# A diffusion layer's kernel: 64 modulation tiles summed on VectorE beside the input projections

## The chip, the cores and the metric

One Trainium2 chip, one core. The metric is device time in microseconds (us), of which the median of several executions is given; a profile shows one execution.

## What is computed

One layer of a hybrid diffusion backbone, all in float32: D = 2048 channels, 512 latent rows, 256 context rows. The part that matters here:

```python
sc_l = silu(c)                                   # one vector of 2048
sc_c = silu(c_ctx)
mod_l = split(sc_l @ w_mod + b_mod, 6)           # w_mod: 2048 x (6 * 2048)
mod_c = split(sc_c @ w_mod + b_mod, 6)
hl = layernorm(x) * (1 + mod_l[1]) + mod_l[0]
hc = layernorm(ctx) * (1 + mod_c[1]) + mod_c[0]
fl, al, gl, ql, kl, vl = split_groups(hl @ w_in + b_in)      # w_in: 2048 x 4608
kc, vc = (hc @ w_in[:, OFF_K:] + b_in[OFF_K:]) split in two
x = ln_affine(ALPHA * x + mod_l[2] * mix(fl, al, gl, ql, kl, vl, kc, vc) @ w_out)
h = layernorm(x) * (1 + mod_l[4]) + mod_l[3]
out = ln_affine(ALPHA * x + mod_l[5] * moe(h))
```

The modulation is a product of one vector per stream with a 100 MB matrix. Parts 0 and 1 are needed for both streams and ahead of the input projection (hl, hc); parts 2 to 5 are needed for the latent stream alone, and only behind the mixer.

## The kernel before

Every engine has its own instruction list, written out by hand; semaphores order them. The input weights are 36 tiles (each a [128 x 2048] block of 1 MB: 16 blocks of 128 rows by 128 output channels). The modulation weights are 96 tiles of 1 MB, tile n = 16 i + k holding rows 128k to 128k+127 of part i, 2048 columns wide.

**Stage one** (until about 104 us) works through modulation tiles 0 to 31 (parts 0 and 1) as loads bring them, in a ring of six slots of 1 MB (slots 0 to 5, load function at line 425, wait and issue at lines 427 and 428). `mod_tile` (line 552) multiplies a tile's four column quarters at four column positions of the array, with 32 stationary columns that repeat the two vectors, and sums over k in a PSUM bank. When 16 tiles are in, ScalarE copies the bank to a row buffer (`mod_row_out`, line 939), TensorE transposes it in four products (`mod_turn`, line 563), ScalarE copies the columns into `mods` (`mod_cols_out`, line 944) and POOL adds the bias (`mod_bias`, line 1578).

**Stage two** (about 112 to 680 us) is the 36 input tiles, in the order v (tiles 0 to 7), k (8 to 15), a (16 to 19), g (20 to 23), f (24 to 27), q (28 to 35), the list PHASES. A tile n lies in ring slot 0 or 3 by turns. ScalarE rounds it to a high part (`in_high`, line 967), VectorE makes the low part in place (`in_low`, line 1186), and TensorE (`in_tile`, line 593) multiplies high by high, high by low and low by high for 16 blocks: 48 products of 512 columns with the latent rows (line 605), in v and k 48 more of 256 columns with the context rows (line 607). ScalarE then empties the bank. The high and low parts have two buffers by parity, so a tile's load may start when the tile two before it has been multiplied.

Beside tiles 0 to 31 TensorE runs two modulation tiles each (tiles 32 to 95, parts 2 to 5; slots 1, 2, 4, 5), behind the input tile's products, in the loop that begins at line 626. The transposes of parts 2 to 5 stand behind tiles 8, 16, 24 and 32. SyncE's queue issues, in loops of two input tiles, w_in, w_mod, w_mod, w_in, w_mod, w_mod (lines 437 to 450); each issue first waits until its slot has been used, and the queue goes on to the next only then.

VectorE in stage two, tile by tile (loop over n at about line 1218): `in_low(n+1)`; for n under 8 the value additions of tile n (lines 1222 and 1223), which wait for TensorE's transposes of it (line 616); from n = 24 on 12 taps of the convolution (line 1210), of 124 in all. POOL meanwhile sends each head's values to memory (line 1601), rotates the keys of tiles 8 to 15 and the queries of tiles 28 to 35 (three operations, lines 1610, 1611, 1613, behind four copies of ScalarE, line 1000), and sends the keys (line 1620).

**Behind stage two** come the convolution's sums (line 643), the Fourier maps, the attention, the output projection and a mixture of experts whose 88 MB x 3 of weights are loaded by routing; SyncE loads what these need after the input tiles.

Of the kernel before, what the change touches and what calls it, by code (L numbers as in the profile page):

```python
# [18 lines left out]
ALU = mybir.AluOpType  # L19
# [3 lines left out]
P = 128  # L23
# [46 lines left out]
def build(nc, consts, dfts, params, x, ctx_in, w_mod, w_in, b_v, w_fourier, w_pw, w_out, ln_a, ln_f,  # L70
          w_r, w_gate, w_up, w_down, out):
    stack = ExitStack()
    with stack:
# [96 lines left out]
        mod_row = [wr.rearrange("p k n -> p (k n)")[:, 0:S] if i != 1 else at(167, S) for i in range(6)]  # L170
# [225 lines left out]
        MOD_IT, IN_IT = 16, 18  # L396
        N_TILES = 2 * IN_IT
        filled = lambda s: (N_MOD01 - s + 5) // 6
# [7 lines left out]
        wo_fills = [filled(s) + (IN_IT if s % 3 == 0 else MOD_IT) for s in range(6)]  # L406
# [5 lines left out]
        def _(sp):  # L412
# [24 lines left out]
            j0 = 0  # L437
            for _, tile0, n_it in PHASES:
                n_mod = min(n_it, MOD_IT - j0)
                with sp.Fori(0, n_mod) as j:  # L440
                    for s in range(6):
                        if s % 3 == 0:
                            src = w_in[bass.ds(j * 2 + (tile0 + s // 3), 1), :, :]
                        else:
                            src = w_mod[bass.ds(j * 4 + (N_MOD01 + 4 * j0 + s - 1 - s // 3), 1), :, :]
                        load(s, src.rearrange("o p n -> p (o n)"), j + (j0 + filled(s) + 1))
                for j in range(n_mod, n_it):
                    for u in range(2):
                        load(3 * u, w_in[tile0 + 2 * j + u], j0 + j + filled(3 * u) + 1)
                j0 += n_it  # L450
# [91 lines left out]
        def _(pe):  # L542
# [9 lines left out]
            def mod_tile(s, n):  # L552

                i, k = divmod(n, KD)
                if k == 0 and i >= 2:
                    pe.wait_ge(mod_col_ready, i - 1)
                take(s)
                for q in range(4):
                    mm = nc.tensor.matmul(bank[4 + i % 2][32 * q:32 * q + 32, :], cond[:, k, :], ring_row[:, s, q * S:(q + 1) * S],  # L559
                                          start=(k == 0), stop=(k == KD - 1), tile_position=(0, 32 * q))  # L560
                mm.then_inc(ring_used[s], 1)

            def mod_turn(i):

                pe.wait_ge(mod_row_ready, i + 1)
                for q in range(4):
                    mm = nc.tensor.transpose(bank[4 + i % 2][:, q * P:(q + 1) * P], mod_row[i][:, q * P:(q + 1) * P], ident)
                mm.then_inc(mod_turned, 1)
# [58 lines left out]
            for kind, _, n_it in PHASES:  # L627
                for j in range(2 * n_it):
                    in_tile(n, kind in ("v", "k"))
                    if n in (8, 16, 24):  # L630
                        mod_turn(1 + n // 8)
                    if n < 2 * MOD_IT:
                        for q in range(2):
                            mod_tile(3 * (n % 2) + 1 + q, N_MOD01 + 2 * n + q)
                    elif n == 2 * MOD_IT:
                        mod_turn(5)
# [295 lines left out]
        def _(act):  # L932
# [10 lines left out]

            def mod_cols_out(i):
# [59 lines left out]
            for kind, tile0, n_it in PHASES:  # L1004
                for j in range(2 * n_it):
# [26 lines left out]
                    if n in (7, 15, 23, 31):  # L1032
                        i = 2 + n // 8
                        mod_row_out(i, 5, filled(5) + n // 2 + 1)
                    if n in (8, 16, 24, 32):
                        mod_cols_out(1 + n // 8)
# [120 lines left out]
        def _(dve):  # L1157
# [43 lines left out]

            cw = par("conv_w").rearrange("p (k t) -> p k t", t=CW)
# [14 lines left out]
            for n in range(N_TILES):  # L1217
                if n + 1 < N_TILES:
                    in_low(n + 1)
                if n < HEADS:  # L1220
# [346 lines left out]
        def _(pool):  # L1567
# [10 lines left out]
            def mod_bias(i):  # L1578

                m_i = mods[:, i * KD:(i + 1) * KD, :]  # L1580
                pool.wait_ge(mod_col_ready, i + 1)
                b = par("b_mod")[:, i * KD:(i + 1) * KD].rearrange("p (k o) -> p k o", o=1).to_broadcast([P, KD, 2])
# [180 lines left out]
```

## Time and profile before

| | |
|---|---|
| time, median of 3 | 2067.17 us (2065.91 to 2073.73) |
| the profiled execution, time | 2066.75 us |
| the profiled execution, span | 2064.9 us |
| TensorE busy | 1766.5 us, 86% |
| VectorE busy | 681.8 us, 33% |
| ScalarE busy | 426.2 us, 21% |
| GpSimd (POOL) busy | 264.8 us, 13% |
| mean granted TensorE clock | 0.918 of full speed |

The span runs from the first to the last instruction; the time holds 1.85 us more around it. PE is TensorE, DVE VectorE, ACT ScalarE, POOL GpSimd, SPq the queue of SyncE that issues loads. "idle before" names what the engine waited for. A matmul of true float32 data is recorded as two matmuls, one of rounded (float32r) data as one. Each record's duration holds its fill and drain, so consecutive ones overlap, and the distance of starts is the cost of one in a row.

### The profile page before, as it was taken

What the parts mean: (1) busy time and instruction counts of PE and PEld (TensorE: products, weight loads), DVE (VectorE), ACT (ScalarE), POOL (GpSimd) and SP (SyncE); (2) the same over time, 40 slices, a digit from 0 to 9 for tenths busy, and PEclk for the clock granted to TensorE, in tenths of its full rate; (3) what the DMA queues carried; (4) which work ended last, traced back from release to release, by engine and by line L of the source; (5) the groups of instructions that cost most, each with busy time, mean ns of one, the idle gap of its engine ahead of it and who ended that gap; (6) DMA issues with size and microseconds to landing.
All of it is one profiled execution on the core that took longest, in us unless ns stands there. A gap on an engine that the chain in (4) does not pass through costs nothing. (4 is left out here: it accounts for less than half of the span.)

```text
span 2064.9 us, 28158 instructions
## 1 busy us (share of the span) xinstructions
PE 1766.5 (86%) x10722; PEld 1017.5 (49%) x10723; DVE 681.8 (33%) x1130; ACT 426.2 (21%) x756; POOL 264.8 (13%) x320
## 2 busy tenths in 40 slices
PE   4789999999999999989999728939876939998874
PEld 0267787777777545557887722313322303332222
DVE  4051111111689128984233541202211202221125
ACT  0261113322224236663121400000000000000001
POOL 0000002210025100000000221202211202221110
PEclk8999999999999998999999559979988969999997
DMA  9955445456662520004212459999999998999945
GB/s 404 400 196 207 172 172 206 189 210 243 245 244 88 204 123 1 1 1 183 82 62 79 179 181 393 401 371 367 395 400 396 399 363 343 395 387 395 395 183 199
DMA packets 149138, 508.60 MB, mean 246 GB/s; under 512 B 11920, under 2 KB 11936, under 8 KB 114896
## 3 DMA queue, kind: packets, MB, share of 16 engines
q1 hardware_dynamic: 138992, 484.00, 60.8%
q0 software_dynamic: 9888, 23.64, 3.0%
q8 instruction: 46, 0.75, 0.1%
q14 instruction: 20, 0.16, 0.0%
q10 hardware_dynamic: 192, 0.05, 0.0%
HBM read 485.07 MB, written 31.74 MB: 250 GB/s over the span
## 5 line engine op out<-in xcount | busy, mean ns | idle before, releaser
L868 PE MATMUL banks<-arena 128*32 128x512 f32 x3072 | 375.6, 637 | 129.8 <-DMA arena<-in_w_up 127.9
L868 PEld LDWEIGHTS banks<-arena 128*32 128x32 f32 x3072 | 98.6, 114 | 361.8 <-issue 358.9
L605 PE MATMUL banks<-lat_high,in_high 128*128 128x512 f32 x576 | 231.5, 402 | 11.1 <-DVE ctx_low L1200 9.6
L605 PE MATMUL banks<-lat_high,in_low 128*128 128x512 f32 x576 | 227.1, 394 | 0.0
L605 PE MATMUL banks<-lat_low,in_high 128*128 128x512 f32 x576 | 226.3, 393 | 0.0
L1186 DVE TENSOR_TENSOR in_low<-arena,in_high 128x2048 fp32r<-128x2048 f32 x36 | 86.6, 2406 | 334.0 <-ACT in_high L967 334.0
L889 PE MATMUL banks<-arena 128*32 128x512 f32 x1568 | 180.1, 599 | 2.1 <-DVE arena L1521 1.1
L1507 DVE COPY arena<-banks 128x512 f32<-128x512 f32 x48 | 33.3, 693 | 448.6 <-PE banks L868 448.6
L559 PE MATMUL banks<-arena 128*32 128x512 f32 x768 | 106.7, 661 | 44.8 <-DMA arena<-in_w_mod 44.8
L605 PEld LDWEIGHTS banks<-lat_high,in_high 128*128 128x128 f32 x576 | 108.5, 188 | 57.6 <-issue 28.0
L605 PEld LDWEIGHTS banks<-lat_low,in_high 128*128 128x128 f32 x576 | 108.6, 189 | 23.6
L605 PEld LDWEIGHTS banks<-lat_high,in_low 128*128 128x128 f32 x576 | 108.5, 188 | 23.9
L1149 ACT ACTIVATE arena<-banks 128x128 f32<-128x128 f32 x48 | 13.4, 279 | 489.3 <-PE banks L877 489.1
L717 PE MATMUL banks<-mix_high,w_high 128*128 128x512 f32 x256 | 101.8, 398 | 2.7 <-DVE w_low L1258 1.9
L717 PE MATMUL banks<-mix_high,w_low 128*128 128x512 f32 x256 | 99.9, 390 | 0.0
L717 PE MATMUL banks<-mix_low,w_high 128*128 128x512 f32 x256 | 99.8, 390 | 0.0
L889 PEld LDWEIGHTS banks<-arena 128*32 128x32 f32 x1568 | 46.3, 110 | 100.2 <-issue 100.2
L967 ACT CAST in_high<-arena 128x2048 fp32r<-128x2048 f32 x36 | 68.8, 1911 | 98.3 <-DMA arena<-in_w_in 98.1
L1210 DVE SCALAR_TENSOR_TENSOR arena<-arena 128x512 f32<-128x512 f32 x120 | 87.3, 798 | 0.0
L1089 ACT ACTIVATE arena<-banks,arena 128x512 f32<-128x512 f32 (+1 forms) x128 | 73.1, 576 | 58.7 <-DVE arena L1273 58.7
L1149 ACT ACT_TABLE_LOAD x16 | 20.5, 1283 | 273.1 <-PE banks L877 273.1
L733 PE MATMUL banks<-arena 64*128 64x512 f32 x128 | 68.1, 703 | 9.3 <-ACT arena L1089 8.1
(292 smaller groups left out, 2307.2 us busy)
## 6 DMA issues: line engine op xcount, KB each, us to landing
arena<-in_w_mod SPq DMA_DIRECT2D x96, 1024.0 KB, 9.3
arena<-in_w_down SPq DMA_DIRECT2D x88, 1024.0 KB, 14.4
arena<-in_w_gate SPq DMA_DIRECT2D x88, 1024.0 KB, 14.2
arena<-in_w_up SPq DMA_DIRECT2D x88, 1024.0 KB, 15.3
arena<-in_w_in SPq DMA_DIRECT2D x36, 1024.0 KB, 4.8
arena<-in_w_out SPq DMA_DIRECT2D x16, 1024.0 KB, 5.6
arena<-expert_rows SPq DMA_DIRECT2D x16, 512.0 KB, 9.3
arena<-in_x SPq DMA_DIRECT2D x4, 1024.0 KB, 10.0
```

What stands on the lines that cost most here:

```text
L559: mm = nc.tensor.matmul(bank[4 + i % 2][32 * q:32 * q + 32, :], cond[:, k, :], ring_row[:, s, q * S:(q + 1) * S], start=(k == 0), stop=(k ...
L605: mm = nc.tensor.matmul(bank[u][:, :], w[:, k, :], x_[k // 4][:, k % 4, :], start=(k == 0 and i == 0), stop=(k == KD - 1 and i == 2))
L717: mm = nc.tensor.matmul(bank[m % 2][:, :], w, x_, start=(k == 0 and i == 0), stop=(k == KD - 1 and i == 2))
L733: nc.tensor.matmul(bank[2 * m][:, :], q, KT[rows, h, 0:S], start=True, stop=True)
L868: mm = nc.tensor.matmul(bank[2][i * B:(i + 1) * B, :], xgT[:, k, :], WGU[s][:, c, n, kk * DE:(kk + 1) * DE], start=(k < 2), stop=(k >= KD ...
L889: mm = nc.tensor.matmul(bank[1][q * B:(q + 1) * B, :], actT[:, c, :], WD[s][:, c, q * S:(q + 1) * S], start=(c == 0), stop=(c == KE - 1), ...
L967: nc.scalar.copy(in_hi_r[u], ring[:, 3 * u, :, :]).then_inc(w_hi_ready, 1)
L1089: e = nc.scalar.activation(E[:, s % 3, m, lo:lo + w], bank[2 * m + i][:, 0:w], ACT.Exp, bias=nmax[:, n, :], accum_out=zpart[:, 2 * n + i, :])
L1149: nc.scalar.activation(sil, bank[3][:, 0:KE * 2 * B].rearrange("p (k h n) -> p k h n", h=2, n=B)[:, :, 0, :], ACT.Silu).then_inc(silu_done, 1)
L1186: v.tensor_tensor(in_lo_r[n % 2], ring[:, 3 * (n % 2), :, :], in_hi_r[n % 2].bitcast(F32), ALU.subtract).then_inc(w_split, 1)
L1210: o = v.scalar_tensor_tensor(conv[:, k, :], glu[:, k, tap:tap + S], cw[:, k, tap:tap + 1], conv[:, k, :], ALU.mult, ALU.add)
L1507: v.tensor_copy(gu, bank[2][:, :]).then_inc(gu_ready, 1)
```

## The change

Modulation tiles 32 to 95 leave TensorE. VectorE multiplies each with its column of the latent vector, one value per partition, and adds it to a running row `mod_acc` [128 x 2048] in the place of ring slot 5 (the first of a part overwrites it). After 16 tiles, TensorE multiplies each 128-column block of that row by a column of ones, which sums over partitions and puts the result into columns: 16 one-column products per part, behind input tiles 5, 10, 15 and 21. ScalarE copies the 16 columns. The context stream's values of parts 2 to 5 are no longer made. Three sums stand behind `in_low(n+1)` for each tile n from 0 to 20, and one for n = 21. The queue issues three modulation loads behind each input load, into slots 1, 2 and 4, and its loops are written out.

```diff
@@ -167,7 +167,8 @@
         sig = at(168, NCV, S)
         glu = at(176, NCV, UW)
         conv = at(176 + NCV * UW / 256, NCV, S)
-        mod_row = [wr.rearrange("p k n -> p (k n)")[:, 0:S] if i != 1 else at(167, S) for i in range(6)]
+        mod_row = [wr.rearrange("p k n -> p (k n)")[:, 0:S], at(167, S)]
+        mod_acc = at(136, D)
 
         AT = at(0, 2, 6, S)
         E = at(24, 3, 2, NT)
@@ -393,8 +394,11 @@
 
 
         PHASES = (("v", 28, 4), ("k", 20, 4), ("a", 4, 2), ("g", 8, 2), ("f", 0, 2), ("q", 12, 4))
-        MOD_IT, IN_IT = 16, 18
+        IN_IT = 18
         N_TILES = 2 * IN_IT
+        MOD_SLOTS = (1, 2, 4)
+        N_SUMS = N_MODT - N_MOD01
+        SUM_TILES = [(KD * g + KD - 1) // 3 for g in range(4)]
         filled = lambda s: (N_MOD01 - s + 5) // 6
         ATT_STEPS = HEADS * TS
         TURN_FROM = 14
@@ -403,7 +407,8 @@
 
         split_at = {ATT_STEPS - 4 + k: (k,) for k in range(8)}
         split_at.update({ATT_STEPS + 4: (8, 9), ATT_STEPS + 5: (10, 11), ATT_STEPS + 6: (12, 13), ATT_STEPS + 7: (14,)})
-        wo_fills = [filled(s) + (IN_IT if s % 3 == 0 else MOD_IT) for s in range(6)]
+        mod_fills = lambda s: len(range(MOD_SLOTS.index(s), N_SUMS, 3)) if s in MOD_SLOTS else 0
+        wo_fills = [filled(s) + (IN_IT if s % 3 == 0 else mod_fills(s)) for s in range(6)]
 
         block = stack.enter_context(nc.Block())
@@ -434,20 +439,13 @@
 
             for n in range(N_MOD01):
                 load(n % 6, w_mod[n], n // 6 + 1)
-            j0 = 0
+            n = 0
             for _, tile0, n_it in PHASES:
-                n_mod = min(n_it, MOD_IT - j0)
-                with sp.Fori(0, n_mod) as j:
-                    for s in range(6):
-                        if s % 3 == 0:
-                            src = w_in[bass.ds(j * 2 + (tile0 + s // 3), 1), :, :]
-                        else:
-                            src = w_mod[bass.ds(j * 4 + (N_MOD01 + 4 * j0 + s - 1 - s // 3), 1), :, :]
-                        load(s, src.rearrange("o p n -> p (o n)"), j + (j0 + filled(s) + 1))
-                for j in range(n_mod, n_it):
-                    for u in range(2):
-                        load(3 * u, w_in[tile0 + 2 * j + u], j0 + j + filled(3 * u) + 1)
-                j0 += n_it
+                for j in range(2 * n_it):
+                    load(3 * (n % 2), w_in[tile0 + j], filled(3 * (n % 2)) + n // 2 + 1)
+                    for i in range(3 * n, min(3 * n + 3, N_SUMS)):
+                        load(MOD_SLOTS[i % 3], w_mod[N_MOD01 + i], filled(MOD_SLOTS[i % 3]) + i // 3 + 1)
+                    n += 1
             sp.wait_ge(mod_col_ready, 6)
             sp.dma_start(wr.rearrange("p k n -> p (k n)"), w_r).then_inc(consts_in, 16)
@@ -552,8 +550,6 @@
             def mod_tile(s, n):
 
                 i, k = divmod(n, KD)
-                if k == 0 and i >= 2:
-                    pe.wait_ge(mod_col_ready, i - 1)
                 take(s)
                 for q in range(4):
                     mm = nc.tensor.matmul(bank[4 + i % 2][32 * q:32 * q + 32, :], cond[:, k, :], ring_row[:, s, q * S:(q + 1) * S],
@@ -565,6 +561,14 @@
                 pe.wait_ge(mod_row_ready, i + 1)
                 for q in range(4):
                     mm = nc.tensor.transpose(bank[4 + i % 2][:, q * P:(q + 1) * P], mod_row[i][:, q * P:(q + 1) * P], ident)
+                mm.then_inc(mod_turned, 1)
+
+            def mod_sum_turn(i):
+
+                pe.wait_ge(mod_row_ready, i + 1)
+                pe.wait_ge(mod_col_ready, i - 1)
+                for k in range(KD):
+                    mm = nc.tensor.matmul(bank[4 + i % 2][:, k:k + 1], mod_acc[:, k * P:(k + 1) * P], ones[:, 0:1], start=True, stop=True)
                 mm.then_inc(mod_turned, 1)
 
             pe.wait_ge(consts_in, 16)
@@ -627,13 +631,8 @@
             for kind, _, n_it in PHASES:
                 for j in range(2 * n_it):
                     in_tile(n, kind in ("v", "k"))
-                    if n in (8, 16, 24):
-                        mod_turn(1 + n // 8)
-                    if n < 2 * MOD_IT:
-                        for q in range(2):
-                            mod_tile(3 * (n % 2) + 1 + q, N_MOD01 + 2 * n + q)
-                    elif n == 2 * MOD_IT:
-                        mod_turn(5)
+                    if n in SUM_TILES:
+                        mod_sum_turn(2 + SUM_TILES.index(n))
                     if kind == "v":
                         turn_values(j)
                     n += 1
@@ -941,6 +940,11 @@
                 ring_need(s, n)
                 nc.scalar.copy(mod_row[i], bank[4 + i % 2][:, :]).then_inc(mod_row_ready, 1)
 
+            def mod_sums_out(i):
+
+                act.wait_ge(mod_turned, i + 1)
+                nc.scalar.copy(mods[:, i * KD:(i + 1) * KD, 0:1], bank[4 + i % 2][:, 0:KD].rearrange("p (k o) -> p k o", o=1)).then_inc(mod_col_ready, 1)
+
             def mod_cols_out(i):
 
                 act.wait_ge(mod_turned, i + 1)
@@ -1029,11 +1033,8 @@
                         nc.scalar.activation(glu[:, j, PAD:PAD + S], bank[u][:, :], ACT.Identity, bias=bias).then_inc(tile_bank_free, 1)
                     else:
                         nc.scalar.activation(sig[:, j, :], bank[u][:, :], ACT.Sigmoid, bias=bias).then_inc(tile_bank_free, 1)
-                    if n in (7, 15, 23, 31):
-                        i = 2 + n // 8
-                        mod_row_out(i, 5, filled(5) + n // 2 + 1)
-                    if n in (8, 16, 24, 32):
-                        mod_cols_out(1 + n // 8)
+                    if n in SUM_TILES:
+                        mod_sums_out(2 + SUM_TILES.index(n))
                     n += 1
                 if kind in "agf":
                     act.wait_ge(tile_bank_free, n + 2)
@@ -1199,6 +1200,25 @@
                     dve.wait_ge(x_hi_ready, 2 * k)
                     v.tensor_tensor(ctx_lo_r[(k - 1) // 4][:, (k - 1) % 4, :], ctxT[:, k - 1, :], ctx_hi_r[(k - 1) // 4][:, (k - 1) % 4, :].bitcast(F32), ALU.subtract).then_inc(x_split, 1)
 
+            def mod_sum(i):
+
+                g, k = divmod(i, KD)
+                slot = MOD_SLOTS[i % 3]
+                n_before = filled(slot) + i // 3
+                dve.wait_ge(ring_full[slot], 16 * (n_before + 1))
+                if k == 0:
+                    if g == 0:
+                        dve.wait_ge(ring_used[5], filled(5) + 1)
+                    else:
+                        dve.wait_ge(mod_turned, g + 2)
+                    o = v.tensor_scalar_mul(mod_acc, ring_row[:, slot, :], cond[:, k, 0:1])
+                else:
+                    o = v.scalar_tensor_tensor(mod_acc, ring_row[:, slot, :], cond[:, k, 0:1], mod_acc, ALU.mult, ALU.add)
+                o.then_inc(ring_used[slot], 1)
+                dve.wait_ge(ring_used[slot], n_before + 2)
+                if k == KD - 1:
+                    dve.sem_inc(mod_row_ready, 1)
+
             cw = par("conv_w").rearrange("p (k t) -> p k t", t=CW)
 
             def conv_tap(tap, k):
@@ -1217,6 +1237,8 @@
             for n in range(N_TILES):
                 if n + 1 < N_TILES:
                     in_low(n + 1)
+                for i in range(3 * n, min(3 * n + 3, N_SUMS)):
+                    mod_sum(i)
                 if n < HEADS:
                     dve.wait_ge(v_turned, n + 1)
                     v.tensor_tensor(V_part[:, n, 0:TS, :], bank[6][:, :].rearrange("p (t n) -> p t n", n=P), bv[:, n].to_broadcast([P, TS, P]), ALU.add)
@@ -1577,9 +1599,10 @@
 
             def mod_bias(i):
 
-                m_i = mods[:, i * KD:(i + 1) * KD, :]
+                w = 2 if i < 2 else 1
+                m_i = mods[:, i * KD:(i + 1) * KD, 0:w]
                 pool.wait_ge(mod_col_ready, i + 1)
-                b = par("b_mod")[:, i * KD:(i + 1) * KD].rearrange("p (k o) -> p k o", o=1).to_broadcast([P, KD, 2])
+                b = par("b_mod")[:, i * KD:(i + 1) * KD].rearrange("p (k o) -> p k o", o=1).to_broadcast([P, KD, w])
                 if i in (1, 4):
                     gp.tensor_tensor(m_i, m_i, b, ALU.add).then_inc(mod_one, 1)
                     pool.wait_ge(mod_one, 1 if i == 1 else 2)
```

## Rows read from the trace of the kernel before

**Rows 1.** Busy time by stretch: PE, PEld, DVE, ACT, POOL, clock, DMA share, GB/s.
```profile
200.00:250.00 50.00, 50.00 (x304) 41.10 (x303) 8.92 (x7) 6.43 (x7) 1.66 (x2) 1.00 0.48 177
```

**Rows 2.** Timeline at the end of an input tile: start us, us, engine, line, operation.
```profile
567.12 0.39 PE L605 MATMUL banks<-lat_high,in_low 128*128 128x512 f32 x1
...
567.69 0.35 SPq L428 DMA_DIRECT2D arena<-in_w_in  x1
...
569.29 0.50 PE L605 MATMUL banks<-lat_high,in_high 128*128 128x512 f32 x1
```

**Rows 3.** Timeline of SyncE's queue: input loads in v, and in a.
```profile
252.06 0.35 SPq L428 DMA_DIRECT2D arena<-in_w_in  x1
...
271.34 0.35 SPq L428 DMA_DIRECT2D arena<-in_w_in  x1
...
463.52 0.35 SPq L428 DMA_DIRECT2D arena<-in_w_in  x1
...
476.48 0.35 SPq L428 DMA_DIRECT2D arena<-in_w_in  x1
```

**Rows 4.** Timeline of ScalarE: it empties late q tiles, and the last.
```profile
656.69 0.69 ACT L993 ACTIVATE arena<-banks,arena 128x512 f32<-128x512 f32 x1 [4.68 <-PE banks L605]
...
667.57 0.69 ACT L993 ACTIVATE arena<-banks,arena 128x512 f32<-128x512 f32 x1 [3.97 <-PE banks L605]
...
680.18 0.69 ACT L993 ACTIVATE arena<-banks,arena 128x512 f32<-128x512 f32 x1 [9.30 <-PE banks L605]
```

**Rows 5.** One-column products on the timeline, and their stretch (columns of Rows 1).
```profile
693.61 6.58 PE L662 MATMUL banks<-arena 128*128 128x1 f32 x32 [2.89 <-ACT arena L1050]
...
693.00:700.30 7.30, 6.69 (x33) 6.69 (x34) 0.07 (x1) 0.56 (x2) 0.00 (x0) 0.58 1.03 406
```

**Rows 6.** VectorE: durations ns min/median/max; and its timeline.
```profile
L1210 DVE SCALAR_TENSOR_TENSOR arena<-arena x120: 733/742/1784, 542.1 to 670.8; 128x512 f32<-128x512 f32 x120
L1177 DVE TENSOR_SCALAR arena<-arena x6: 1346/1346/1349, 12.4 to 36.8; 128x2048 f32<-128x2048 f32 x6
133.50 0.69 DVE L1198 TENSOR_TENSOR lat_low<-arena,lat_high 128x512 fp32r<-128x512 f32 x1
...
537.38 2.87 DVE L1229 TENSOR_TENSOR arena<-arena 128x512 f32<-128x512 f32 x4
...
548.07 2.29 DVE L1186 TENSOR_TENSOR in_low<-arena,in_high 128x2048 fp32r<-128x2048 f32 x1 [0.57 <-ACT in_high L967]
550.28 8.03 DVE L1210 SCALAR_TENSOR_TENSOR arena<-arena 128x512 f32<-128x512 f32 x12
```

**Rows 7.** Issue to landing: input loads, then modulation loads issued at 465.4 and 478.4.
```profile
DMA to landing us min/median/max: 4.7/4.8/5.0
...
DMA to landing us min/median/max: 7.9/7.9/7.9
...
DMA to landing us min/median/max: 10.3/10.3/10.3
```

**Rows 8.** Timeline: four issues in a row; the in_low of the load of 271.34.
```profile
1.64 1.91 SPq L416 DMA_DIRECT2D arena<-in_x  x4
...
278.20 2.29 DVE L1186 TENSOR_TENSOR in_low<-arena,in_high 128x2048 fp32r<-128x2048 f32 x1 [3.33 <-ACT in_high L967]
```

**Rows 9.** POOL's value stores: count, KB each, median us to landing.
```profile
value_rows<-arena POOLq DMA_DIRECT2D x8, 384.0 KB, 8.4
```

**Rows 10.** A rotation's first operation alone; POOL and VectorE when rotations meet taps.
```profile
313.74 1.08 POOL L1610 TENSOR_TENSOR arena<-arena 128x512 f32<-128x512 f32 x1 [14.63 <-ACT arena L1000]
...
635.76 2.89 POOL L1610 TENSOR_TENSOR arena<-arena 128x512 f32<-128x512 f32 x1 [5.90 <-ACT arena L1000]
...
639.13 2.72 DVE L1186 TENSOR_TENSOR in_low<-arena,in_high 128x2048 fp32r<-128x2048 f32 x1 [1.43 <-ACT in_high L967]
641.78 9.06 DVE L1210 SCALAR_TENSOR_TENSOR arena<-arena 128x512 f32<-128x512 f32 x12
```

**Rows 11.** VectorE's timeline: in_low(1).
```profile
135.83 2.29 DVE L1186 TENSOR_TENSOR in_low<-arena,in_high 128x2048 fp32r<-128x2048 f32 x1 [1.31 <-ACT in_high L967]
```

## The prediction, made blind

> **What bounds the kernel now.** I read the busy shares first (the table above: TensorE 86%, VectorE 33%), then the busy time by stretch, then the timelines of TensorE and of the load queue. In the stage that the change touches, the 36 input tiles from about 112 to 680 us, a stretch shows TensorE busy for the whole of its 50 us at the full clock, VectorE for 8.9, the DMA engines for half [rows 1]. So here TensorE bounds, and whatever leaves it would shorten the stage, if nothing else closes up. The stages behind wait for this one's end (the value load, convolution sums and attention follow it), so I carry a difference at 680 us to the end unchanged.
>
> How a tile closes is in [rows 2]. The queue issues the next input weights 0.2 us after a tile's last product, then two modulation loads, and TensorE starts the next tile 1.94 us later than it could: from 567.12 plus one product's pitch of 0.23 (10.88 us over 48 products) to 569.29. The tile pitch is 19.3 us in v (k has the same products, without the value transposes) and 13.0 from a on [rows 3]; late q, without modulation tiles, shows 10.88 [rows 4]. Without them v would take 17.3 and k at most that.
>
> **What TensorE gains.** 32 pairs at 1.94 us leave it: 62 us. The 16 transposes that leave I count at nothing. Four sets of 16 one-column products come. The nearest row is the 16 such products of the variance, 32 records in 6.6 us, near half the clock (granted 0.58) [rows 5]; at the full clock that would be 3.3. I take 5 us a set, bounds 3.3 and 6.6: 20 us. TensorE alone would end the stage 42 us earlier.
>
> **What VectorE and the load queue get.** A sum is a product with a column plus the running row, 128x2048, and it waits for the one before. The 128x512 tap of the same instruction takes 0.742 us; the step from 512 to 2048 elements is 1.60 us in the two-operand subtraction (0.69 to 2.29), so 2.345. Chained operations (four multiplies in 2.87 us) come every 0.727 us instead of their 0.69, so 2.38 each, and three take 7.14 us. The first of a group has one tensor operand, 1.35 us [rows 6]. Busy time is no trouble: in_low and three sums are 9.4 us of a tile.
>
> The Trainium skill (VectorE: DVE Perf Modes, The DRAIN you can't avoid) says that a semaphore after each operation costs nothing extra. By it the sums would pitch at 2.27 and the stage would end some 6 us sooner than my sum; the chained row speaks against it and is what I use.
>
> The order is the trouble. The queue now issues W(n) (input weights of tile n), then the three modulation loads 3n to 3n+2, then W(n+1). Load 3n+2 needs its slot back, so it waits for sum 3n-1, the last of sums(n-1). VectorE does those behind in_low(n), which waits for W(n). So W(n+1) is queued behind VectorE's whole work on W(n), a loop that TensorE isn't in. Before, only TensorE's uses gated the queue. Its length, from issue of W(n):
> - landing of W(n). Alone it is 4.8 us, but it now stands directly behind a modulation load. The input load of 463.52 landed at 468.3, the second modulation load behind it, issued at 465.4, at 473.3: two more MB in 5.0 us, in order [rows 3, 7]. Loads issued 2.38 apart and W(n) 0.5 behind the last thus land W(n) 7.05 us after its issue. Bounds: 4.8 if it passes, 9.5 if it meets the stragglers (one modulation load took 10.3, 2.4 more) [rows 7].
> - landing to in_low's start, ScalarE's cast in it: 278.20 less 271.34 and 4.8, 2.06 us [rows 3, 8]; in_low to the next operation 2.21 [rows 6].
> - three sums 7.14; queue wakes 0.18 [rows 2]; one load issue ahead of W, 0.52 (four issues in 1.91 us [rows 8]).
> Together 19.16 us, against 17.3 and 10.9 that TensorE needs. The loop is the bound in all 19 steps from W(2) to W(21), by 8 us a tile from tile 16 on.
>
> Added to the loop: **Spills.** POOL's value stores (8 times, 384 KB, 8.4 us to land [rows 9]) and key stores (8 times, as large) are issued about when W is; 384 KB at the 2.5 us per MB is 0.9 us. I take 1.0 for 16 steps, 16 us; bounds 0 and 2 each. **Rotations.** A key rotation takes POOL some 3.5 us alone, of which the first of its three operations 1.08; it follows a tile's end by some 4 us, and then VectorE was idle and will be summing. In q, where it met the taps, that operation took 2.89, VectorE's 12 taps 9.06 instead of 8.03, in_low 2.72 for 2.29 [rows 6, 10]: 1.5 us. Sums are three times as long as taps and meet it wholly, so I take 2 us for 8 steps, 16 us; bounds 0 and 3.5. **Turns.** At tiles 5 and 10 VectorE can't overwrite the running row until TensorE has multiplied it out: 2 x 5 us. At tile 15 the next sum waits behind in_low(17), which hides it. **Group starts** save 1 us three times. TensorE idles 2 to 3 us a tile in v and k and may then run some time at half clock, as it did behind the 2.9 us gap at 690.7 [rows 5]; five such microseconds cost 2.5, which the idle covers.
>
> **The sum.** in_low(1) starts at 135.83 [rows 11]; +2.21, one start at 1.39, two sums 4.76, 0.7 of queue: W(2) at 144.9. W(21): 144.9 + 19x19.16 + 16 + 16 + 10 - 3 = 547.9. Sums 60 to 62 come behind in_low(21); load 63 and W(22) go out after sum 60: 7.05+2.06+2.21+2.38+0.7 = 14.4. W(22) lands and is split, then sum 63 and its turn hold TensorE: 7.05+2.06+2.21+2.38+5 = 18.7. Tile 22 starts at 581.0. Fourteen tiles at 10.88 follow: 733.3. There VectorE closes up in q: in_low and 12 taps beside a rotation are 11.7 us (639.13 to 650.84 [rows 10]), more than 10.88, and rotations will come closer together; 12.0 less 10.88 before the last four tiles is 4.5 us (bounds 1.4, about what 680.18 less 667.57 has over 10.88 now [rows 4], and 9). The stage ends at 737.8 instead of 680.2 [rows 4]: 57.6 us later. Where do TensorE's 42 us go? Into waiting in tiles 1 to 22; only tiles 22 to 31 keep 1.94 each.
>
> The profiled execution took 2066.75 us (span 2064.9), 0.4 below the median of 2067.17; so 2124.4 us, +2.8%. A difference under 0.5% (10 us) can't be told here from none.
>
> **Rivals.**
> - *Exclusive blocking.* Rotations and sums don't slow but stop each other, so every rotation costs VectorE its whole 3.5 us: 8 x 1.5 more in k, and 13.7 us a tile in late q, 7 more. For it: POOL's 1.08 became 2.89 beside VectorE. Against: the taps grew by 1.0 only [rows 6, 10]. 2124.4 + 19 = 2143. The Trainium skill (SBUF — State Buffer, SBUF: two separate sides) tells of such a lock, held for a whole instruction, when VectorE has two SBUF inputs.
> - *Nothing adds.* Spills and rotations cost nothing and a turn 3.3: 32 + 5 + 3 less, 2084 to 2092, still slower. This is my own low end.
> - *Faster: W passes the modulation loads.* The place is the landing of W(n): at 4.8 us, with nothing added, the loop is 16.9, under TensorE's 17.3, and only tiles 16 to 21 wait. W(21) at 144.9 + 14x17.2 + 5x16.9 + 7 = 477; with the 33.1 to tile 22, 152.3 and 4.5 the end is at 667, 13 us earlier: 2053. The loop's mean decides: at 18.2 us (21.2 less 57.6 over 19 steps) the stage ends as now, above it is slower. My mean is 21.2, the bare loop 19.2. The landings in order [rows 3, 7] speak against.
> - *Faster: no such loop.* If modulation loads didn't wait for the sums (the change does not queue as I read it), TensorE's gain stays, less 3 us in q: 2028. The text of the load order speaks against.
>
> **Chances.** Forecast loop with its additions, its low end included: 0.72. Blocking: 0.12. W passes: 0.06 (2053). No loop: 0.04 (2028). An in-between landing near the deciding 18.2: 0.06, no difference. So faster 0.10, same 0.06, slower 0.84. The range takes the first two: from 2080 (nothing adds, cheap turns) to 2155 (blocking with a straggling landing in half the tiles).
>
> **What would show it.** Right: W issues 19 to 22 us apart up to W(21) in tiles of every kind, then 11; TensorE waits for in_low in nearly every tile to 22, 2 to 3 us in v, about 8 in a and g; sums of 2.35 us, longer in k; modulation loads issued directly after a sum; the last input tile ends near 738. Wrong: a pitch of 17 in v and k, or W issued at a tile's end; then the loop is not closed. A pitch over 23 would mean that landing or blocking was underpriced.

## The result and the profile after

The changed kernel takes 2138.27 us (median of 4, 2133.1 to 2141.42) against 2066.54 for the kernel before beside it: a ratio of 1.033, 95% interval 1.031 to 1.036, so 72 us slower. The profiled execution took 2140.96 us (span 2139.1). 71.4 of the span's 74.2 us more stand between 112 and 752 us, in stage two; the rest of the text reads there.

VectorE's busy time rose to 837.2 us (39%), TensorE's hardly fell (1761.9 us, 82%). The two stretches of stage two, in the columns of [rows 1]:

```profile
200.00:250.00 50.00, 42.93 (x226) 37.17 (x226) 24.53 (x14) 5.57 (x7) 1.66 (x2) 0.89 0.55 205
500.00:550.00 50.00, 35.15 (x128) 27.52 (x127) 24.34 (x11) 7.57 (x6) 0.00 (x0) 0.83 0.45 174
```

Where TensorE had been busy for all of its 50 us, it is now busy for 42.9 in v and 35.2 in a to f. No engine is full in either stretch, and the clock that was 1.00 is 0.89 and 0.83. A stage in which nothing is full is paced by a chain of waits, and the first queue to look at is the one that the change rewrote, SyncE's. One turn of it, from an input load to the next (timeline, three engines and queues):

```profile
407.65 0.43 SPq L433 DMA_DIRECT2D arena<-in_w_in  x1
...
416.94 1.91 ACT L971 CAST in_high<-arena 128x2048 fp32r<-128x2048 f32 x1 [9.08 <-DMA arena<-in_w_in]
...
418.95 2.29 DVE L1187 TENSOR_TENSOR in_low<-arena,in_high 128x2048 fp32r<-128x2048 f32 x1 [11.71 <-ACT in_high L971]
421.16 7.83 DVE L1216 SCALAR_TENSOR_TENSOR arena<-arena 128x2048 f32<-128x2048 f32 x3
...
423.53 5.83 SPq L433 DMA_DIRECT2D arena<-in_w_mod  x3
429.40 0.43 SPq L433 DMA_DIRECT2D arena<-in_w_in  x1
```

Read it as a ring: the input load of 407.65 lands 9.29 us later (416.94), the cast lets in_low start at 418.95, the sums follow at 421.16, each modulation load is issued as a sum ends, and only behind the third of them does the next input load go out, at 429.40. TensorE isn't in it. Before, the same load was issued 0.2 us after TensorE's last product of a tile [rows 2].

The input loads of tiles 2 to 21 go out at 144.3, 166.0, 187.3, 209.2, 230.8, 256.6, 276.7, 298.5, 320.5, 342.7, 370.0, 388.7, 407.7, 429.4, 452.0, 474.9, 494.3, 514.8, 534.9 and 553.9: 21.6 us apart on average, 21.9 up to tile 15, in v and k (before: 19.3), and 20.8 from there to tile 21, in a and g (before: 13.0 [rows 3]). What that does to the engines, in the table of waits of stage two (waits in us, times, longest):

```profile
ACT in_high L971 <- DMA arena<-in_w_in: 325.2, 33, 19.2
...
PE banks L609 <- DVE in_low L1187: 40.1, 15, 7.3
...
PE banks L571 <- DVEq L1220: 26.8, 4, 12.5
...
DVE arena L1214 <- PE banks L571: 14.1, 2, 7.2
...
PE banks L620 <- ACT arena L1019: 10.6, 7, 2.5
```

ScalarE waits 325 us for input weights (the same view of the kernel before has 98.1); TensorE waits 40 us for low parts, 27 for a finished sum ahead of its one-column products, 11 ahead of the value transposes; VectorE waits 14 for TensorE to free the running row. The one-column products and the start of the tile behind the last of them (timeline of TensorE):

```profile
245.71 6.68 PE L571 MATMUL banks<-arena 128*128 128x1 f32 x32 [3.04 <-DVEq L1220]
...
361.16 6.99 PE L571 MATMUL banks<-arena 128*128 128x1 f32 x32 [8.49 <-DVEq L1220]
...
474.60 6.99 PE L571 MATMUL banks<-arena 128*128 128x1 f32 x32 [12.54 <-DVEq L1220]
...
581.53 4.77 PE L571 MATMUL banks<-arena 128*128 128x1 f32 x32 [2.74 <-DVEq L1220]
...
590.15 0.63 PE L609 MATMUL banks<-lat_high,in_high 128*128 128x512 f32 x1
...
591.39 0.40 PE L609 MATMUL banks<-lat_low,in_high 128*128 128x512 f32 x1
```

Each set stands behind a wait, and three of four run at 0.21 or 0.22 us a record, the last at 0.15. Tile 22 starts at 586.16 with products of 0.63 us, 0.43 apart, until 590.9, and then has them 0.23 apart: half of the clock and all of it. From there the tiles are 10.88 us apart, until q's taps meet the rotations again. VectorE's timeline in q, which answers to [rows 10]:

```profile
674.06 12.61 DVE L1230 SCALAR_TENSOR_TENSOR arena<-arena 128x512 f32<-128x512 f32 x12
...
701.66 8.03 DVE L1230 SCALAR_TENSOR_TENSOR arena<-arena 128x512 f32<-128x512 f32 x12
...
711.82 13.45 DVE L1230 SCALAR_TENSOR_TENSOR arena<-arena 128x512 f32<-128x512 f32 x12
...
727.40 10.74 DVE L1230 SCALAR_TENSOR_TENSOR arena<-arena 128x512 f32<-128x512 f32 x12
```

And ScalarE's timeline there, as it empties the last tiles, which answers to [rows 4]:

```profile
723.93 0.69 ACT L997 ACTIVATE arena<-banks,arena 128x512 f32<-128x512 f32 x1 [4.21 <-PE banks L609]
...
740.25 0.69 ACT L997 ACTIVATE arena<-banks,arena 128x512 f32<-128x512 f32 x1 [9.60 <-PE banks L609]
...
751.62 0.69 ACT L997 ACTIVATE arena<-banks,arena 128x512 f32<-128x512 f32 x1 [8.05 <-PE banks L609]
```

The tile behind the taps of 13.45 us is ready 16.3 us after the one before it in place of 10.9. The stage ends at 751.62; before, at 680.18.

### The profile page after: what moved, and what is told of

The parts are those of the page before. It is cut to its first block and busy times, and to the rows that moved or that the text cites. A ratio compares the mean times of both kernels' runs of the same rounds, so it can differ in the third digit from the quotient of the medians.

```text
span 2139.1 us, 27224 instructions
## 1 busy us (share of the span) xinstructions
PE 1761.9 (82%) x10322; PEld 1050.3 (49%) x10323; DVE 837.2 (39%) x1194; ACT 422.5 (20%) x752; POOL 292.9 (14%) x320
## 5 line engine op out<-in xcount | busy, mean ns | idle before, releaser
L867 PE MATMUL banks<-arena 128*32 128x512 f32 x3072 | 380.2, 644 | 129.6 <-DMA arena<-in_w_up 127.7
L609 PE MATMUL banks<-lat_high,in_high 128*128 128x512 f32 x576 | 241.7, 420 | 49.7 <-DVE in_low L1187 40.1
L867 PEld LDWEIGHTS banks<-arena 128*32 128x32 f32 x3072 | 99.0, 115 | 365.9 <-issue 363.1
L609 PE MATMUL banks<-lat_low,in_high 128*128 128x512 f32 x576 | 236.1, 410 | 0.0
L609 PE MATMUL banks<-lat_high,in_low 128*128 128x512 f32 x576 | 234.5, 407 | 0.0
L888 PE MATMUL banks<-arena 128*32 128x512 f32 x1568 | 179.2, 596 | 2.1 <-DVE arena L1543 1.1
L609 PEld LDWEIGHTS banks<-lat_high,in_high 128*128 128x128 f32 x576 | 115.0, 200 | 83.7 <-DVE in_low L1187 46.2
L1216 DVE SCALAR_TENSOR_TENSOR arena<-arena 128x2048 f32<-128x2048 f32 x60 | 148.1, 2468 | 1.4
L609 PEld LDWEIGHTS banks<-lat_low,in_high 128*128 128x128 f32 x576 | 114.6, 199 | 26.0
L609 PEld LDWEIGHTS banks<-lat_high,in_low 128*128 128x128 f32 x576 | 114.1, 198 | 26.8
L1230 DVE SCALAR_TENSOR_TENSOR arena<-arena 128x512 f32<-128x512 f32 x120 | 95.8, 869 | 0.0
L555 PE MATMUL banks<-arena 128*32 128x512 f32 x256 | 42.4, 742 | 47.9 <-DMA arena<-in_w_mod 47.9
L1633 POOL TENSOR_TENSOR arena<-arena 128x512 f32<-128x512 f32 x16 | 32.0, 1998 | 339.1 <-ACT arena L1004 339.1
```

Source lines behind the costliest of these rows:

```text
L609: mm = nc.tensor.matmul(bank[u][:, :], w[:, k, :], x_[k // 4][:, k % 4, :], start=(k == 0 and i == 0), stop=(k == KD - 1 and i == 2))
L867: mm = nc.tensor.matmul(bank[2][i * B:(i + 1) * B, :], xgT[:, k, :], WGU[s][:, c, n, kk * DE:(kk + 1) * DE], start=(k < 2), stop=(k >= KD ...
L888: mm = nc.tensor.matmul(bank[1][q * B:(q + 1) * B, :], actT[:, c, :], WD[s][:, c, q * S:(q + 1) * S], start=(c == 0), stop=(c == KE - 1), ...
L1216: o = v.scalar_tensor_tensor(mod_acc, ring_row[:, slot, :], cond[:, k, 0:1], mod_acc, ALU.mult, ALU.add)
L1230: o = v.scalar_tensor_tensor(conv[:, k, :], glu[:, k, tap:tap + S], cw[:, k, tap:tap + 1], conv[:, k, :], ALU.mult, ALU.add)
```

## The experiments

**Theory:** the 72 us come from the loop, through the one place where the input load is queued behind loads that wait for sums. **Rivals:** VectorE has too much to do in a tile; the loads are too many for the DMA engines; sums and rotations block each other. The first experiments take away the loop and leave VectorE's work and the megabytes as they are. All runs are compared with the kernel before on the same chip (median 2066.6 us for experiments 1, 2, 3 and 6, and 2070.5 for 4, 5 and 7).

**1. The modulation loads one place later in the queue.** Nothing else is changed; the same 64 MB, sums and waits.

```diff
                     load(3 * (n % 2), w_in[tile0 + j], filled(3 * (n % 2)) + n // 2 + 1)
-                    for i in range(3 * n, min(3 * n + 3, N_SUMS)):
-                        load(MOD_SLOTS[i % 3], ...)
+                    if n >= 1:
+                        load_mod(n - 1)
                     n += 1
```

> The kernel after, with the three modulation loads of tile n queued behind the input load of tile n+1 instead of ahead of it; nothing else moves. Loop theory (an input load stands behind a load that waits for VectorE's work on the input load before): the loop now spans two tiles, some 10 us a tile, so TensorE bounds again. Input loads go out at tile ends, 17.3 us apart in v and k and 11 from a on, and land in 5 to 7 us. From the kernel before: 62 us of pairs leave, four sets of one-column products (5 to 6.7 us each) and some 9 us more of waiting for VectorE's taps in q come, so 2030 to 2045 us. Rival 1 (VectorE's sums delay in_low by themselves, by their time or by memory contention): the order of loads changes nothing of that, 2120 to 2140. Rival 2 (TensorE's clock or the one-column products carry the loss): four sets are 27 us at most, so at least 2100 stays.

Measured: 2041.84 us, ratio 0.987 [0.984, 0.990], 96 us below the changed kernel and 25 below the one before. The whole loss was in that order: VectorE's work, the loads' volume and the rotations are all still there. The queue's timeline shows the input load back at the end of a tile, and its modulation loads behind it, which wait for nothing:

```profile
193.90 0.34 SPq L433 DMA_DIRECT2D arena<-in_w_in  x1
194.28 1.64 SPq L433 DMA_DIRECT2D arena<-in_w_mod  x3
212.37 0.34 SPq L433 DMA_DIRECT2D arena<-in_w_in  x1
```

But they are 18.5 us apart, where the prediction has 17.3 for a v tile without modulation tiles. TensorE's own timeline has the cause:

```profile
193.58 0.28 PE L616 MATMUL banks<-ctx_high,in_low 128*128 128x256 f32 x1
194.81 0.88 PE L625 MATMUL banks<-arena 128*128 128x128 f32 x6 [0.95 <-ACT arena L1024]
```

The value transposes need ScalarE's copies of the bank just finished. Two modulation tiles used to stand between; now TensorE waits 1 us in each v tile. Two more things cost here: ahead of the last one-column set TensorE waits 3.57 us, and the set takes 5.78 where the others take 3.6 to 3.9; and products at half clock follow all four sets, for 3.2, 3.2, 6.1 and 5.7 us.

**2. The sums ahead of in_low.** The queue is the changed kernel's; VectorE does sums(n) before in_low(n+1), so that the sums hang on the load before.

```diff
+                for i in range(3 * n, min(3 * n + 3, N_SUMS)):
+                    mod_sum(i)
                 if n + 1 < N_TILES:
                     in_low(n + 1)
-                for i in range(3 * n, min(3 * n + 3, N_SUMS)):
-                    mod_sum(i)
```

> The kernel after, with VectorE's three sums of tile n ahead of in_low(n+1) instead of behind it; loads in the order of after. Loop theory: the last modulation load no longer waits for the input load in front of it, the loop spans two tiles here too, and the time falls to 2030 to 2050 us though the queue's order is untouched. Theory of queue order alone (modulation loads in front of input loads cost by their landing, 2.5 us each): input loads still land late, 2110 or more. Theory that sums slow in_low: they now stand directly ahead of it, so it gets worse than after, over 2138.

Measured: 2056.53 us, ratio 0.995 [0.993, 0.997], 6.5 us above the expected range. The loop opens from the other side too: 82 us come back with the queue's order untouched. The price is that in_low now waits for sums, and TensorE for it (table of waits of stage two):

```profile
PE banks L609 <- DVE in_low L1187: 21.1, 5, 5.5
```

So it needs both orders together, the queue's and VectorE's, to close the ring. These two experiments can't say which of the ring's terms weighs what: in both of them the input loads also land in 4.8 us (median) again, since the modulation loads are no longer issued directly ahead of them. Experiments 3 to 5 keep the ring and change one term each.

**3. Value stores two heads later.** A store's issue waits until in_low two tiles on is done, so it no longer goes out directly behind an input load.

```diff
                 pool.wait_ge(v_added, h + 1)
+                pool.wait_ge(w_split, h + 3)
                 pool.dma_start(v_cols[:, :, h * P:(h + 1) * P], V_part[:, h, :, :]).then_inc(v_spilled, 16)
```

> The kernel after, with POOL's value store of head h held until in_low(h+2) is done, so that it no longer moves beside that tile's input load. In after the input loads of v landed 8.3 to 10.2 us after issue, those late in a and g 7.0 to 7.2. If the store causes the difference, input loads of tiles 2 to 9 land in 7.0 to 7.4 us, seven or eight steps of the loop are 2.2 us shorter each, and the time is 2138 less 16 to 19: about 2120. If the modulation loads just ahead cause it, landings stay at 8.3 to 10 and the time at 2138.

Measured: 2128.04 us, ratio 1.029 [1.027, 1.032]: 10 us less, about half of what was expected of a store as the sole cause of late landings. Input loads landed 7.0 to 9.6 us after their issue in v, where the changed kernel has 8.3 to 10.2.

**4. Modulation loads of an eighth of a row** (64 KB in place of 1 MB). Order, waits and sums are kept. This leaves out the data of columns 128 to 2047 of modulation parts 2 to 5, so the values that scale the mixer's output and the experts' input differ, and the routing with them: the experts' line (L868) ran 3264 products in place of 3072. Its time can therefore not be read to the end; stage two can.

```diff
-                        load(MOD_SLOTS[i % 3], w_mod[N_MOD01 + i], ...)
+                        sp.wait_ge(ring_used[MOD_SLOTS[i % 3]], ...)
+                        sp.dma_start(ring_row[:, MOD_SLOTS[i % 3], 0:P], w_mod[N_MOD01 + i][:, 0:P])...
```

> Order, waits and sums of the changed kernel kept, but each modulation load brings only the first 128 of 2048 columns (64 KB in place of 1 MB), so the sums of parts 2 to 5 read old numbers in the rest. Loop theory with landing in order: W(n+1) no longer queues behind a full MB and lands in about 5 us in place of 8.8; steps of 17.5 to 18.5 us in place of 21.6; 2065 to 2090 us. Rival 1, landings are late because of the value and key stores beside them: they stay at 8 us or more wherever stores run (v and k), fall only from tile 16 on, and the time is 2110 to 2130. Rival 2, the wait is for VectorE and not for the data: about 2138.

Measured: 2099.31 us in all; stage two ends at 674.5, 77.1 us earlier than in the changed kernel, which with the same work behind it would be 2061. Input loads go out 17.7 us apart on average. Their landings, in the changed kernel and in this run:

```profile
DMA to landing us min/median/max: 6.9/8.8/10.2
...
DMA to landing us min/median/max: 4.7/5.0/6.8
```

The value and key stores are still beside those of v and k, whose median is 5.2; behind them, in a and g, it is 4.8. So the stores alone add 0.4 us in the median and 2 at most, and most of what the changed kernel's landings have above 4.8 comes of the full megabytes queued just ahead. One turn (queue, ScalarE, VectorE):

```profile
430.42 0.43 SPq L433 DMA_DIRECT2D arena<-in_w_in  x1
...
435.27 1.91 ACT L972 CAST in_high<-arena 128x2048 fp32r<-128x2048 f32 x1 [5.13 <-DMA arena<-in_w_in]
...
437.28 2.29 DVE L1188 TENSOR_TENSOR in_low<-arena,in_high 128x2048 fp32r<-128x2048 f32 x1 [7.28 <-ACT in_high L972]
439.49 7.12 DVE L1217 SCALAR_TENSOR_TENSOR arena<-arena 128x2048 f32<-128x2048 f32 x3
...
447.02 0.43 SPq L433 DMA_DIRECT2D arena<-in_w_in  x1
```

4.85 to landing, 2.01, 2.21, 7.12 and 0.41 are 16.60 us: the prediction's loop term by term, with the landing at 4.8 and the two queue terms at 0.41 in place of 0.70. Between 413 and 480 us every step is 16.6 to 17.1 us. This is also the place of the rival that W passes the modulation loads, whose loop it put at 16.9.

**5. Sums over 512 columns.** All loads are whole. Each sum after a part's first works on columns 0 to 511 alone, so columns 512 to 2047 of parts 2 to 5 lack k = 1 to 15; routing differs as above.

```diff
-                    o = v.scalar_tensor_tensor(mod_acc, ring_row[:, slot, :], cond[:, k, 0:1], mod_acc, ALU.mult, ALU.add)
+                    o = v.scalar_tensor_tensor(mod_acc[:, 0:S], ring_row[:, slot, 0:S], cond[:, k, 0:1], mod_acc[:, 0:S], ALU.mult, ALU.add)
```

> Order of the changed kernel kept; each chained sum works on 512 of the 2048 columns, so it should take about 0.75 us in place of 2.35, while the 63 MB of modulation loads stay (what is left out: three quarters of each part's sum over k = 1 to 15). Loop theory: the three sums are a term of the loop, so a step loses 4.8 us, but the loads are then issued closer together and W lands behind three queued MB, 10 us in place of 8.8; steps of 17 to 18.5 us in place of 21.6, TensorE's own 18.5 a floor in v; 2065 to 2090 us. Rival 1, the sheer volume of loads sets the pace and VectorE's work isn't in the chain: unchanged, 2125 to 2140. Rival 2, landing grows by all that the sums give back: above 2110.

Measured: 2181.72 us in all, again with 3264 products (L867). Stage two ends at 704.9, 46.7 us earlier than in the changed kernel; 2138.3 - 46.7 would be 2092, just above the range of the loop and below both rivals (2110 and 2125 at least). Steps are 19.2 us on average in place of 21.6. So VectorE's time is in the ring. One turn's sums (VectorE) and loads (queue), and the landings of the input loads:

```profile
414.39 2.32 DVE L1216 SCALAR_TENSOR_TENSOR arena<-arena 128x512 f32<-128x512 f32 x3
...
415.16 1.92 SPq L433 DMA_DIRECT2D arena<-in_w_mod  x3
...
DMA to landing us min/median/max: 4.8/11.5/13.2
```

Three sums take 2.32 us here, 4.8 less. Half of that comes back as landing: the median landing is 11.5 us and not 8.8, with three megabytes now issued within 2 us ahead of each input load. I had expected 10.

**6. Fewer taps beside the rotations.** Experiment 1, with VectorE doing 9 taps a tile in place of 12 from tile 29 on.

```diff
-                    for _ in range(12 if n < N_TILES - 1 else CW * NCV):
+                    for _ in range(12 if n < 29 else 9 if n < N_TILES - 1 else CW * NCV):
```

> e1's load order, and 9 instead of 12 convolution taps a tile from tile 29 on (the last tile takes what is left, 10). In after each rotation of POOL cost the taps beside it 2.7 us, so that VectorE needed 10.3 + 2.7 us a tile in q against TensorE's 10.9. With 9 taps it is 8.2 + 2.7 = 10.9. If that is the bound in q, TensorE's waits for in_low in q go and the time is 8 to 10 us below e1, 2020 to 2035. If POOL's rotations take their time in proportion to the gaps that VectorE leaves, the waits go too. If TensorE's waits in q come from the input load's landing, it equals e1.

Measured: 2039.73 us (2032.2 to 2043.9), ratio 0.986 [0.983, 0.990]: 2 us below experiment 1, which is within the spread, where 8 to 10 were expected. The local effect is there: TensorE's waits for in_low fell from 8.8 to 0.6 us between 112 and 665 us. ScalarE empties the first and the last q tile, in experiment 1 and in this run:

```profile
574.97 0.69 ACT L1002 ACTIVATE arena<-banks,arena 128x512 f32<-128x512 f32 x1 [4.16 <-PE banks L614]
...
661.69 0.69 ACT L1002 ACTIVATE arena<-banks,arena 128x512 f32<-128x512 f32 x1 [7.95 <-PE banks L614]
...
563.23 0.69 ACT L1002 ACTIVATE arena<-banks,arena 128x512 f32<-128x512 f32 x1 [4.22 <-PE banks L614]
...
640.29 0.69 ACT L1002 ACTIVATE arena<-banks,arena 128x512 f32<-128x512 f32 x1 [7.59 <-PE banks L614]
```

From the first to the last are 77.1 us in place of 86.7: 9.7 less, as expected. (The 11.7 us at the first q tile are not the edit's, which begins behind it: in this execution the third set had no products at half clock behind it, and the fourth waited 0.6 us in place of 3.6.) But 19 taps are left over and run until 644.3, and what follows waits for them: VectorE's next operation starts 10.2 us after the last q tile, in place of 3.4. Most of what was taken from the tiles came back behind them.

**7. Both stalls of experiment 1 filled.** Experiment 1's queue; the value transposes of tile n stand inside tile n+1 behind its fifth block, the one-column products behind its ninth, and 10 taps a tile from tile 29 on.

```diff
                 for k in range(KD):
                     ...
+                    if k == 4 and 1 <= n <= HEADS:
+                        turn_values(n - 1)
+                    if k == 8 and n - 1 in SUM_TILES:
+                        mod_sum_turn(2 + SUM_TILES.index(n - 1))
```

> Load order of the first experiment (modulation loads of tile n queued behind the input load of n+1). The value transposes of tile n are issued inside tile n+1 (after its fifth block of products), the one-column products of a finished part likewise after the ninth block of the next tile, and VectorE does 10 taps a tile from tile 29 on in place of 12. If TensorE's pitch of 18.5 in v came from its wait for ScalarE's copies: 17.3 to 17.5 there, 8 to 9 us off; no stretch at half clock before tile 22, 5 to 6 us off; TensorE's waits for in_low in q mostly gone, of which the end of the taps gives back most, 2 to 8 off. 2041.8 less 15 to 23: 2019 to 2027. Rival, the pitch in v is set by something else (landing, VectorE): v stays at 18.5 and the time at 2030 to 2040.

Measured: 2029.17 us, ratio 0.981 [0.978, 0.984]: the fastest version by its median, 41 us below the kernel before on its chip, 12.7 below experiment 1 and 2 above the expected range. The input loads in v go out at 175.36, 192.87 and 210.47, 17.5 apart, so ScalarE's copies were the cause of the 18.5. No wait is left around a set: in the 20 us from amid the first of them on TensorE is busy throughout (busy time by stretch, columns of [rows 1]).

```profile
240.00:260.00 20.00, 20.00 (x112) 17.55 (x112) 16.96 (x11) 2.95 (x4) 1.66 (x2) 0.91 0.76 290
```

The last set and the products behind it, on TensorE's timeline:

```profile
489.39 3.63 PE L576 MATMUL banks<-arena 128*128 128x1 f32 x32
492.88 0.49 PE L614 MATMUL banks<-lat_high,in_high 128*128 128x512 f32 x1
...
494.38 0.63 PE L614 MATMUL banks<-lat_high,in_high 128*128 128x512 f32 x1
```

The expectation had "no stretch at half clock before tile 22", and that was wrong. This set takes 3.63 us at the full clock, but 1.5 us after it products run at half clock, 0.43 apart, for 3.4 us. Behind the other three it is 3.7, 5.2 and 6.1 us: 18 us in all, of which half is lost, as in experiment 1. That is more than the 2 us by which the range was missed. A step with a set is 5 to 7 us longer than its neighbours, not 3.6. The stage ends 16.7 us earlier than in experiment 1 (last q tile 644.96 in place of 661.69), 10.1 of them ahead of the first q tile. Not all of the 10.1 are the edit's: experiment 6, without it, was there 1.7 us earlier still. What is the edit's is the 1 us in each v tile and the wait ahead of the last set.

## Why the prediction was right, and where it was off

The forecast was 2124.4 us and the measurement is 2138.3, in the range and on the forecast's side. The mechanism held: opening the loop alone, from either side, turned 1.033 into 0.987 and 0.995, and its terms could be varied one by one. *W passes* and *no such loop* fell with the landings and with the waits. (The sum of *W passes* keeps the 33.1 us ahead of tile 22, in which two landings of 7.05 are; at its own 4.8 it would end 4.5 us sooner.) *Exclusive blocking*, at 2143, is nearer in the total, but not in its place: in k, where it put 12 us more than the forecast, the rotations cost 9 less. In q alone its 7 us more were near what came.

Term by term, up to the input load of tile 21 (predicted 547.9, measured 553.9, sum of the offsets below 6):

- **Landing of W, the term that was mis-sized.** 7.05 us and 1.0 for a spill in 16 of 19 steps, 150 us in all; measured 168.5 (8.9 a step, 6.9 to 10.2): +18. The pitch of 2.5 us per megabyte between two queued loads was too little. In a and g, with no store near, four of the six still needed 8.4 to 9.7 us, though the modulation loads ahead landed in 4.9 (median over the loop); the last two took 7.3 and 7.05, as predicted. Why W mostly comes over 4 us after the last of those loads, and not 2.65, stays open. Experiment 4 puts the stores' part at 0.4 us in the median when no megabyte is queued ahead, experiment 3 gives 10 us in all for moving eight of them.
- **Rotations.** 16 us predicted; a group of three sums took 7.12 us without one and at most 8.55 with one, some 7 us in all: -9. The same rotation costs taps 2.7 us, below.
- **Turns.** 10 us predicted; VectorE waited 6.90 and 7.21: +4. The set ran near half the clock behind TensorE's wait and took 6.7 to 7.0 us, the upper bound of [rows 5] and a little over, not the 5 in the middle. The third was hidden behind in_low, as forecast.
- **Sums.** 7.14 us for three; measured 7.12. In the prediction's aside on the Trainium skill (VectorE: DVE Perf Modes, The DRAIN you can't avoid), a pitch of 2.27 us was set against 2.38: the trace shows 4.74 us for two and 7.12 for three, a pitch of 2.38, so the chained row was the right one.
- **The rest** (start 0.6 earlier, group starts, the queue some 0.3 us quicker a step) gives back 7.

Behind it, tile 22 starts 32.3 us after the load of tile 21 (predicted 33.1). The prediction let only idle time cover half clock; here the first 4.7 us of tile 22 ran at half clock in the open: +2.4. **The q tail was mis-sized too:** 4.5 us predicted, 10.7 measured. Together 6.0 - 0.8 + 2.4 + 6.2 = 13.8 us, which is 751.6 less 737.8. That the total came so near is partly luck: terms that missed by 18, 9, 4, 7, 2 and 6 us mostly cancelled.

Of the signs, the one on TensorE's waits for in_low (2 to 3 us in v, about 8 in a and g) was too high: from tile 3 on its waits for in_low in v are 0.7 us and those for the value transposes 1 to 2.5, and in a and g it waits 2.2 to 7.3 us for in_low. The clock was lower there (0.89 and 0.83), so its own products filled more of the turn.

One step was wrong without showing in the time: a v tile without modulation tiles takes TensorE 18.5 us, not 17.3, because those tiles had covered ScalarE's copies. The loop was longer than both, so it cost nothing here; as soon as the loop was gone, it did, and experiment 7 brought the tile to 17.5.

## What to carry to other kernels

A queue that issues in order carries a wait on to all that stands behind it. Before a load is put ahead of another, ask what frees its slot, and follow that engine's list back: if it passes through the load behind, a ring is closed, its length is a landing and all the work of the engines in it, and no busy share shows it. The cure was to let the load that gates the next stage go first and the one that waits go behind; nothing else had to change. And work that leaves a full engine may have been covering something: look at what it stood in front of.

## What was not expected of the hardware

A set of 32 one-column records took 3.63 us at the full clock, and 4.8 to 7.0 us behind a wait of 2.7 to 12.5 us. Without any wait it took 3.6 to 4.5 us in experiments 1 and 7, and behind each such set the wide products ran at half clock for 3.2 to 6.1 us, though TensorE had not waited ahead of it. It isn't so behind every set: in experiment 6 the third one (at 411.83, 3.73 us) has products 0.23 us apart behind it and a granted clock of 1.00 throughout. What tips it stays open.

A key or query rotation costs VectorE 2.7 us beside 512-column taps (10.74 in place of 8.03 for twelve; the 13.45 met two) and at most 1.4 us beside 2048-column sums, where POOL's three operations took 8.3 us (from 312.96 to 321.23) in place of some 3.5. The other side can lose more (timeline of POOL, changed kernel; its first line is a rotation's first operation, 1.08 us when alone [rows 10]):

```profile
705.13 7.72 POOL L1633 TENSOR_TENSOR arena<-arena 128x512 f32<-128x512 f32 x1 [10.78 <-ACT arena L1004]
712.81 1.54 POOL L1634 TENSOR_TENSOR arena<-arena 128x512 f32<-128x512 f32 x1
```

It started while VectorE was amid the twelve taps of 701.66, which took their undisturbed 8.03 us; POOL's operation ended only behind them and the in_low that followed. The Trainium skill (SBUF — State Buffer, SBUF: two separate sides) tells of a lock held for a whole instruction. Here POOL's side of it shows as 7.72 us for 1.08, longer than one tap of 0.74, while VectorE paid 2.7 of a rotation's 3.5 beside taps and less beside sums. In these rows the one that arrives while the other runs without a gap is the one that pays; no run here tests that by itself.
